# A hybrid decoder layer in fp32 on one core: the residual additions of the second token half moved from VectorE to accumulating transfers

## The edit

In half 1 VectorE only scales. After each pair of scaled `oT` tiles GpSimd's queue issues a transfer that reads the original `x` rows in DRAM and adds them into the tiles, which now lie in `xT`; these columns of `x` are no longer loaded before. When all four have landed, the sums are stored in the output in DRAM. At the end, after each pair of scaled `fT` tiles, GpSimd's queue issues a transfer that adds the pair into that output. ScalarE's squares of half 1 are taken two at a time, at hidden tiles 6 to 9 instead of one at a time at 4 to 11.

```diff
@@ SyncE's queue, at its end
-            for k in range(KT):
-                eng.wait_ge(y_rd, KT + k + 1)
-                eng.dma_start(yT_d[:, k, half_cols[1]], xT[:, k, half_cols[1]]).then_inc(stored, 16)
...
-            eng.wait_ge(stored, 16 * KT)
+            eng.wait_ge(stored, 16 * 4)
@@ GpSimd's queue
             eng.wait_ge(v_mm, KSTEPS)
-            eng.dma_start(regX[:, :], xT_d).then_inc(x_again, 16)
+            x_rows = xT_d.rearrange("p (k t) -> p k t", t=NT)
+            eng.dma_start(xT[:, :, half_cols[0]], x_rows[:, :, half_cols[0]]).then_inc(x_again, 16)
...
+            c = half_cols[1]
+            for i in range(4):
+                k2 = slice(2 * i, 2 * i + 2)
+                eng.wait_ge(o_rd, 2 * i + 2)
+                eng.dma_start(xT[:, k2, c], x_rows[:, k2, c], accum_op=ALU.add).then_inc(x1_in[i], 16)
+            for i in range(4):
+                eng.wait_ge(x1_in[i], 16)
+            eng.dma_start(yT_d[:, :, c], xT[:, :, c]).then_inc(x1_stored, 16)
             for k in range(KT):
                 eng.wait_ge(y_rd, k + 1)
                 eng.dma_start(yT_d[:, k, half_cols[0]], xT[:, k, half_cols[0]]).then_inc(first_stored, 16)
+            eng.wait_ge(x1_stored, 16)
+            for i in range(4):
+                k2 = slice(2 * i, 2 * i + 2)
+                eng.wait_ge(f_rd, 2 * i + 2)
+                eng.dma_start(yT_d[:, k2, c], fT[:, k2, c], accum_op=ALU.add).then_inc(stored, 16)
@@ ScalarE
-                    eng.wait_ge(x1_rd, hf * KT + k + 1)
+                    eng.wait_ge(*((x1_in[k // 2], 16) if hf else (x1_rd, k + 1)))
...
-                        if 4 <= j < 12:
-                            residual_squares(1, range(j - 4, j - 3))
+                        if 6 <= j < 10:
+                            residual_squares(1, range(2 * j - 12, 2 * j - 10))
@@ VectorE, last_results
-                for k in range(KT + 1):
-                    if k < KT:
-                        now = mark(vec.tensor_tensor(fT[:, k, c], fT[:, k, c], rstd[:, c], ALU.mult))
-                    if k >= 1:
-                        eng.wait_ge(dve_step, scaled)
-                        vec.tensor_tensor(xT[:, k - 1, c], xT[:, k - 1, c], fT[:, k - 1, c], ALU.add).then_inc(y_rd, 1)
-                    scaled = now
+                for k in range(KT):
+                    vec.tensor_tensor(fT[:, k, c], fT[:, k, c], rstd[:, c], ALU.mult).then_inc(f_rd, 1)
@@ VectorE, residual
-                link(vec.tensor_tensor(oT[:, k, c], oT[:, k, c], rstd[:, c], ALU.mult))
-                vec.tensor_tensor(xT[:, k, c], xT[:, k, c], oT[:, k, c], ALU.add).then_inc(x1_rd, 1)
+                vec.tensor_tensor(xT[:, k, c], oT[:, k, c], rstd[:, c], ALU.mult).then_inc(o_rd, 1)
@@ VectorE, normalized_input
-                eng.wait_ge(x1_rd, (hf + 1) * KT)
+                if hf == 0:
+                    eng.wait_ge(x1_rd, KT)
+                else:
+                    for landed in x1_in:
+                        eng.wait_ge(landed, 16)
@@ VectorE, the MLP's loop
-                        if 3 <= j < 11:
-                            residual(1, j - 3)
+                        if 3 <= j < 7:
+                            residual(2 * j - 6)
+                            residual(2 * j - 5)
```

More of the change, by code:

```diff
@@ L371, in build @@
         h_lo_rd = sem("h_lo_rd")
+        o_rd = sem("o_rd")
+        x1_in = [sem(f"x1_in{i}") for i in range(4)]
+        x1_stored = sem("x1_stored")
+        f_rd = sem("f_rd")
         sum_rd = sem("sum_rd")
@@ L1412, in last_results, with residual @@
                 c = half_cols[1]
-                for k in range(KT + 1):
-                    if k < KT:
-                        now = mark(vec.tensor_tensor(fT[:, k, c], fT[:, k, c], rstd[:, c], ALU.mult))
-                    if k >= 1:
-                        eng.wait_ge(dve_step, scaled)
-                        vec.tensor_tensor(xT[:, k - 1, c], xT[:, k - 1, c], fT[:, k - 1, c], ALU.add).then_inc(y_rd, 1)
-                    scaled = now
-            def residual(hf, k):
-                c = half_cols[hf]
-                link(vec.tensor_tensor(oT[:, k, c], oT[:, k, c], rstd[:, c], ALU.mult))
-                vec.tensor_tensor(xT[:, k, c], xT[:, k, c], oT[:, k, c], ALU.add).then_inc(x1_rd, 1)
+                for k in range(KT):
+                    vec.tensor_tensor(fT[:, k, c], fT[:, k, c], rstd[:, c], ALU.mult).then_inc(f_rd, 1)
+            def residual(k):
+                c = half_cols[1]
+                vec.tensor_tensor(xT[:, k, c], oT[:, k, c], rstd[:, c], ALU.mult).then_inc(o_rd, 1)
             def normalized_input(hf, k):
                 c = half_cols[hf]
-                eng.wait_ge(x1_rd, (hf + 1) * KT)
+                if hf == 0:
[3 more added lines that the diff above has]
+                        eng.wait_ge(landed, 16)
                 if k >= 4:
```

## What the kernel has to compute

```python
def _rmsnorm(x, g):
    y = x * lax.rsqrt(jnp.mean(x * x, axis=-1, keepdims=True) + EPS)
    return y * g

def _layer(x, ...):
    ...                                  # RG-LRU heads and sparse attention heads
    mix = jnp.concatenate([lru * gelu(gate), att], axis=-1) @ w_out
    x = x + _rmsnorm(mix, g_post_mix)                                # first residual
    f = jnp.square(jax.nn.relu(_rmsnorm(x, g_pre_ffn) @ w_ff1)) @ w_ff2
    x = x + _rmsnorm(f, g_post_ffn)                                  # second residual
    return x, ...
```

## The kernel as it stood

| what | value |
|---|---|
| time, median of 3 runs | 814.69 us (814.33 to 814.77) |
| span of the profiled execution | 814.0 us |
| PE (TensorE) busy | 772.5 us, 95% |
| DVE (VectorE) busy | 513.2 us, 63% |
| ACT (ScalarE) busy | 450.3 us, 55% |
| POOL (GpSimd) busy | 100.9 us, 12% |
| chain that ended last, by engine | PE 84%, DVE 5%, ACT 4%, DMA 3% |
| PE bank L1950 (the MLP's products) in that chain | 48% of the span |

### One profiled run, no edit

One profiled execution on the slowest core, in us unless ns is written; L12 is line 12 of the kernel. 1 busy time (PEld: TensorE's weight loads), 2 busy tenths in 40 slices (PEclk: granted clock), 3 DMA queues, 4 the chain that ended last, 5 costly groups with the idle time before them and its releaser, 6 DMA issues.

```text
span 814.0 us, 17256 instructions
## 1 busy us (share of the span) xinstructions
PE 772.5 (95%) x6315; PEld 654.1 (80%) x6315; DVE 513.2 (63%) x984; ACT 450.3 (55%) x902; POOL 100.9 (12%) x113
## 2 busy tenths in 40 slices
PE   5997999999999998999999999999999999999994
PEld 4862577745776653469999999999999999999993
DVE  4638999999574436864878785444447755544444
ACT  4546555511386565766568787443347777633440
POOL 0797353300000001000000000000000100000000
PEclk9998999999999999999999999999999999999997
DMA  8454429999829999643135555555555655555451
GB/s 314 153 167 151 145 105 336 390 394 382 289 65 360 308 339 387 226 163 133 46 115 178 170 170 176 182 169 171 177 173 185 213 180 170 172 176 181 162 174 55
DMA packets 69792, 166.90 MB, mean 205 GB/s; under 512 B 8995, under 2 KB 14628, under 8 KB 69348
## 3 DMA queue, kind: packets, MB, share of 16 engines
q1 hardware_dynamic: 64484, 145.54, 52.6%
q10 hardware_dynamic: 2592, 10.59, 3.7%
q0 software_dynamic: 2656, 9.98, 3.3%
HBM read 161.40 MB, written 4.67 MB: 204 GB/s over the span
## 4 chain that ended last, share of the span: by engine, by line
PE 84%; DVE 5%; ACT 4%; DMA 3%; issue 3%; SPq 1%; DVEq 0%; ACTq 0%
PE bank L1950 48%; PE bank L1517 9%; PE bank L1757 5%; PE bank L1931 5%; PE bank L1627 3%; PE bank L1733 3%; PE bank L1662 3%; DMA regX<-in_cv 1%; DMA regQ<-in_ck 1%; PE bank L1855 1%; PE bank L1867 1%; DVE scp L1100 1%; PE bank L1600 1%; PE bank L1641 1%; PE bank L1880 1%
## 5 line engine op out<-in xcount | busy, mean ns | idle before, releaser
L1367 DVE TENSOR_TENSOR w_lo<-w_raw,w_hi 128x1024 fp32r<-128x1024 f32 x128 | 156.8, 1225 | 120.4 <-ACT w_hi L927 119.8
L927 ACT CAST w_hi<-w_raw 128x1024 fp32r<-128x1024 f32 x128 | 134.1, 1048 | 88.6 <-DMA w_raw<-in_w_mlp 88.6
L1950 PE MATMUL bank<-hn_hi,w_hi 128*128 128x272 f32 x512 | 148.0, 289 | 0.9 <-ACT regQ L909 0.9
L1950 PE MATMUL bank<-h_lo,w_hi 128*128 128x272 f32 x512 | 148.5, 290 | 0.0
L1950 PE MATMUL bank<-hn_hi,w_lo 128*128 128x272 f32 x512 | 148.1, 289 | 0.0
L1950 PE MATMUL bank<-h_hi,w_hi 128*128 128x272 f32 x512 | 147.7, 289 | 0.0
L1950 PE MATMUL bank<-h_hi,w_lo 128*128 128x272 f32 x512 | 147.6, 288 | 0.0
L1950 PE MATMUL bank<-hn_lo,w_hi 128*128 128x272 f32 x512 | 147.1, 287 | 0.0
L1950 PEld LDWEIGHTS bank<-hn_hi,w_hi 128*128 128x128 f32 x512 | 96.3, 188 | 1.2 <-ACT regQ L909 1.1
L1950 PEld LDWEIGHTS bank<-hn_lo,w_hi 128*128 128x128 f32 x512 | 96.4, 188 | 0.1
L1950 PEld LDWEIGHTS bank<-h_hi,w_hi 128*128 128x128 f32 x512 | 96.5, 188 | 0.0
(11 more groups left out here) (288 smaller groups left out, 1386.3 us busy)
## 6 DMA issues: line engine op xcount, KB each, us to landing
w_raw<-in_w_mlp SPq DMA_DIRECT2D x128, 512.0 KB, 3.4
arena<-in_ck SPq DMA_DIRECT2D x96, 256.0 KB, 5.3
arena<-in_cv SPq DMA_DIRECT2D x96, 256.0 KB, 4.4
regQ<-in_ck SPq DMA_DIRECT2D x32, 256.0 KB
regX<-in_cv SPq DMA_DIRECT2D x32, 256.0 KB, 4.1
wring<-in_w_in ACTq DMA_DIRECT2D x12, 512.0 KB, 5.9
wring<-in_w_in SPq DMA_DIRECT2D x8, 512.0 KB, 8.4
regX<-in_xT SPq DMA_DIRECT2D x4, 544.0 KB, 5.7
```

Of the source, the lines that this page charges most:

```text
L927: nc.scalar.copy(w_hi[n % 4][:, :], w_raw[n % 4][:, :]).then_inc(w_hi_rd, 1)
L1367: vec.tensor_tensor(w_lo[n % 4][:, :], w_raw[n % 4][:, :], w_hi[n % 4][:, :].bitcast(F32), ALU.subtract).then_inc(w_lo_rd, 1)
L1950: ins = pe.matmul(out, lhs[s][:, k * P:(k + 1) * P], rhs(k), start=(first and k == 0 and i == 0), stop=(last and k == KT - 1 and i == 2))
```

## A guess before measuring

The prediction took TensorE to set the time in the middle (0 us change) and every step to count at the end. There -2.8 us for additions and +2.7 us for landing gave nearly nothing: 815.0 us, leaning slow, range 812.8 to 818.4.

## On the chip

The kernel now needs 0.77% more time.

| | median, us | lowest to highest |
|---|---|---|
| before | 814.77 | 814.33 to 816.86 (5 runs) |
| after | 822.07 | 818.81 to 824.91 (5 runs) |

The ratio over all runs is 1.0077, with a 95% interval of 1.0053 to 1.0101: the kernel became slower by 0.77%. The medians lie 7.3 us apart, the means of the five runs 6.2 us. The profiled execution's span went from 814.0 to 820.5 us, 6.5 us more, and that is the difference to be explained from the traces.

The account below looks back on a forecast made before the run.

Parts of the forecast that it names:

- The middle costs nothing.: Half 0's MLP, where half 1's first residual is made: TensorE sets the time and stays as it is, 0 us.
- Taking out the eight additions saves 2.8 us.: End of the kernel: eight scalings alone end near 808.7 us instead of the scale and add chain's 811.56.
- The last transfer lands 4.5 us behind its trigger: End of the kernel: last accumulating transfer, 272 KB queued behind three others, lands 4.5 us after trigger; 2.7 us given back.
- The sum: Whole kernel: -2.8 us for the additions plus 2.7 us for the later landing, nearly nothing, leaning a little slow.
- The strongest way to end slower: End: DMA engines' rate bounds the adding transfers; landing at 816.7 us, time near 818.0, 3.3 us more.
- A chance of 0.35 for slower: Whole kernel: chance of ending slower by over 0.2%; within 0.2% had 0.50, faster by over 0.2% 0.15.

## Looking back

### Why the prediction was wrong: the price of the accumulating transfers, and a closing that no term stood for

The measured outcome first. The forecast was nearly no change, 815.0 us with a range up to 818.4. Replacing the eight last additions of VectorE by four accumulating transfers on GpSimd's queue made the kernel slower by 0.77% over all runs (medians 814.77 and 822.07 us). The main cause is that the DMA engines need 2.6 times as long for accumulating bytes as for plain ones: 8.4 us of each of the 16 engines for 1.11 MB instead of 3.3 us, at the very end of the kernel, where nothing hides them. With that end alone the kernel takes 821.75 us against 815.20; with the same four transfers as plain stores on the same queue, the addition left out, 816.94; with these plain stores on SyncE's queue, 813.54.

1. "The middle costs nothing." Right as far as can be measured. With the first residual's transfers alone the ratio was 1.0007 (0.9984 to 1.0030), and the new waits that TensorE shows there are of 0.3 and 0.5 us, in two of the four traces that have this middle. In the changed kernel's trace the final scalings started 0.2 us later, but that start varies by 4 us over the six traces, so 0.2 us is no measurement of the middle.

2. "Taking out the eight additions saves 2.8 us." Right. VectorE's last result came 2.9 us after the first scaling's start and not 5.7. With plain stores on SyncE's queue the end was 2.1 us shorter (6.0 against 8.1). The other 0.7 us went into the last landing: a store of 272 KB took 2.5 us to land, one of 136 KB 1.8 us (medians). Every kernel that shows this saving with cheap stores leaves the addition out.

3. "The last transfer lands 4.5 us behind its trigger, where the old store took 1.8, so 2.7 us are given back." This is the term that failed. The trigger came at 808.98 us and the last landing was seen at 817.9, 8.9 us later, 6.9 us more than the 2.0 us before, where the prediction had allowed 2.7. The estimate took the last transfer by itself and allowed for a short queue. In fact the engines were full from about 810 to 816 us with all four transfers. GpSimd needed 1.23 us for the descriptors of each, so that those of the last were finished 3.4 us behind VectorE; but the last landing came 5.5 us after that, so the engines and not the descriptors set its time. The runs split the term in the trace: from plain stores on SyncE's queue to plain stores on GpSimd's, the landing came 1.1 us later (5.6 to 6.7 us behind the first scaling's start); accumulating instead of plain moved it by 5.1 us (6.7 to 11.8).

4. The sum had no term for GpSimd's closing, since it took the distance from the last landing to the end of the span as fixed (0.6 us in the prediction, 0.4 to 0.5 us in the trace). When GpSimd issues the last transfers, its drain ends 2.2 to 2.5 us behind the last landing, with accumulation (landing seen 817.9, drain over at 820.3) as without (813.6 and 816.0). With SyncE issuing them it had drained at 650 us already, and the span closed 0.4 us behind the landing. The tail follows the last landing on GpSimd's own queue also where it is hidden: in the kernel before that landing was at 645.5 us and the drain over at 647.7. What the drain waits for in those 2.2 to 2.5 us was not tried.

In the prediction's own terms, by the length of the end in the traces: -2.8 for the additions, as forecast; +6.9 from the last result to the last landing, where it had 2.7; +2.2 from there to the end of the span, where it had nothing; together +6.3 us where it had -0.1.

The same by the causes that the runs set apart: 0.2 us before the end, -2.1 for the shorter chain with plain stores on SyncE's queue, +3.4 for GpSimd's queue (1.1 for the later landing, 2.3 for the closing), +5.0 for accumulation, together 6.5 us, the growth of the span from 814.0 to 820.5.

5. The strongest way to end slower was named as the DMA engines' rate: the four transfers read 2 x 1088 KB, a load of 2176 KB had taken 10.1 us, so the last would land at 816.7 us and the time be 818.0 us. That mechanism was the right one, and the packets needed less than its 10.1 us (they ran from 809.2 to 817.5 us, 8.3 us). It still came out 4.1 us too low, for three reasons. It started the engines at the first trigger, 806.6 us, where the first packets moved at 809.2. It left the closing out: from the landing seen at 817.9 to the end of the span were 2.6 us and not 0.6. And it took a measured time to be 0.7 us above the span of a trace, where this was 1.8 us in every profiled execution whose time is known (822.35 us for a span of 820.5). A chance of 0.35 for slower was too little where no row had the price of an accumulation.

The Trainium skill, page "Collectives: The Full Stack", section "The bandwidth ceiling: the fold count and why AG ≠ RS ≠ AR", says of collectives in a ring that ReduceScatter, whose transfers add, has half the bandwidth of AllGather, whose transfers copy, and that this is because the add needs two source reads and not because of the add itself. The traces here agree in direction, and the factor is larger than two: 38.1% against 14.8% of the engines' time in windows of the same length is 2.6. Which part is the read and which the add was not tried here.

### What to carry to other kernels

An accumulating transfer is a good place for an addition only where its landing is hidden: in the middle of this kernel four of them took 8.1 us of every DMA engine and cost the kernel nothing that could be measured (815.79 us against 815.20), and at its end the same number cost 5 us more than plain stores. Price the end of a kernel by all the bytes over all the DMA engines, from the first packet on, and not by the last transfer alone; then ask which queue issues last, since its closing counts too. Taking additions off the last chain is worth something by itself: 1.7 us, in a kernel that leaves them out and stores on SyncE's queue. The saving was real and the replacement too dear.

### What the runs showed of the hardware

- Accumulating packets took 2.6 times the engine time of plain ones of the same number and size (38.1% against 14.8% of 16 engines over 22 us, 1.11 MB in 1088 packets). It was about the same whether they added into DRAM or into the on-chip tiles (8.4 and 8.1 us of every engine).
- GpSimd spent 1.23 us on an accumulating transfer of 272 KB and 0.71 us on a plain one; the plain ones on its queue went out in 320 packets where SyncE's queue made 1088 of the same bytes, and both took the same engine time (14.3% and 14.8%).
- GpSimd's drain at the program's end outlasts the last landing by 2.2 to 2.5 us when its queue issued last (three kernels). In the kernel before, where SyncE issued last, it outlasted the last landing of GpSimd's own queue by 2.2 us, hidden. The Trainium skill, page "DMA: Bandwidth & Descriptors", section "SWDGE vs HWDGE vs iDMA", says that accumulation is to be had on GpSimd's queue alone. No run here tried another queue for it; if that holds, this closing belongs to the price of an accumulation that ends a kernel.
